# Decoder block on one core: w_out product by column half, expert choice per token tile, fp32r bias parts

### Which function is being tuned?

```python
h = rmsnorm(x, norm1_g)
u, q, k, v, qi, ki, wi, gates = split(h @ w_in)            # 1024 x 3912
y_pool = pool_mixer(u) @ w_branch_pool
y_attn = dsa(q, k, v, qi, ki, wi) @ w_branch_attn          # indexer score, top 64 keys, 8 heads
g_pool, g_attn = split(sigmoid(gates))
x = x + (g_pool * y_pool + g_attn * y_attn) @ w_out
h2 = rmsnorm(x, norm2_g)
top_val, top_idx = top_k(h2 @ router_w + router_b, 4)
comb = scatter(softmax(top_val), top_idx)                  # tokens x 32
for e in range(32):
    lin, up = split(h2 @ w1[e] + b1[e])
    act = (clip(up, -7, 7) + 1) * (min(lin, 7) * sigmoid(1.702 * min(lin, 7)))
    moe += comb[:, e:e+1] * (act @ w2[e] + b2[e])
x = x + moe
x = x + sigmoid(rmsnorm(x, ple_norm_g) @ ple_gate_w) * (p @ ple_proj_w)
return rmsnorm(x, final_g)
```

### What was edited?

- The group of the keys and values is computed second instead of fourth. The indexer's weights (8 columns) are computed together with the indexer's keys, transposed, and turned back by two transposes.
- w_out is loaded into the ring as soon as the last gate group is done, ahead of the first expert's rows; the expert's rows 4 to 7 come behind the last products with w_out, the second expert's rows 0 to 3 earlier.
- The product with w_out goes by token tile and column half, with the transposes for the router between. They read x; norm2_g is multiplied into the router's weights on GpSimd.
- Logits and choice (top 4, mask) are made per token tile, tile 0 ahead of the adds of tile 1. Slot numbers count from 1.
- The bias rows b1 lie in four blocks of 32 partitions: the first two are their rounding to fp32r, the other two the remainder, subtracted by VectorE behind the first tile's choice. One product for each output bank, with a selection of 128 rows, adds both.
- Two of the four embedding products move into the first expert; ple_proj_w is loaded in two halves.

```diff
-    GROUPS = [(C_KI, DH + NH), (C_QI, GW), (C_QI + GW, GW), (C_K, GW), (C_Q, GW), (C_Q + GW, GW),
+    GROUPS = [(C_KI, DH + NH), (C_K, GW), (C_QI, GW), (C_QI + GW, GW), (C_Q, GW), (C_Q + GW, GW),
...
+            wo_v = w_out[0].rearrange("(k p) n -> p k n", p=P)
+            for i in range(2):
+                sp.dma_start(wout_sb[:, 4 * i:4 * i + 4, :], wo_v[:, 4 * i:4 * i + 4, :]).then_inc(wout_in[i], 16)
-            for u in range(0, KD, 2):
+            for u in (0, 2):
                 load_rows(0, u)
-            wo_v = w_out[0].rearrange("(k p) n -> p k n", p=P)
             sp.wait_ge(*done("pe", "yp3"))
-            sp.dma_start(wide[:, 0:4, :], wo_v[:, 0:4, :]).then_inc(wout_in[0], 16)
+            load_odd_rows(1, 0)
             sp.wait_ge(*done("pe", "ya3"))
-            sp.dma_start(wide[:, 4:8, :], wo_v[:, 4:8, :]).then_inc(wout_in[1], 16)
+            load_odd_rows(1, 2)
             sp.wait_ge(*done("pool", "m3"))
             for u in (8, 10):
                 load_down(0, u)
             sp.wait_ge(*done("pe", "wout_low"))
-            load_odd_rows(1, 0)
-            sp.wait_ge(*done("pe", "wout1"))
-            load_odd_rows(1, 2)
-            sp.wait_ge(*done("pe", "logits"))
+            load_rows(0, 4)
+            sp.wait_ge(*done("pe", "wout3"))
+            load_rows(0, 6)
+            sp.wait_ge(*done("pe", "logits1"))
             load_row(1, 4, odd_unit[4], odd_in[4])
...
         # ScalarE, after tile 0's statistics
+                if t == 0:
+                    act.wait_ge(b1_in, 64)
+                    a.activation(b1_parts[:, :, :], b1_rows, ACT.Copy).then_inc(*tell("act", "b1_hi"))
...
         # VectorE
+            add_x1(0)
+            add_x1(1)
+            scale_x1(0)
+            scale_x1(1)
+            evacuate_turned(2, 1, h2T, 7)
+            v.tensor_copy(pick[:, :, :], half_ident[:, :, 0:1].broadcast_to([P, 2, SLOT])).then_inc(picked, 1)
+            choose(0)
+            add_x1(2)
+            scale_x1(2)
+            dve.wait_ge(*done("act", "b1_hi"))
+            v.tensor_tensor(b1_parts[DH:P, :, :], b1_rows[DH:P, :, :], b1_parts[DH:P, :, :].bitcast(f32), ALU.subtract)\
+                .then_inc(*tell("dve", "b1_lo"))
+            add_x1(3)
+            evacuate_turned(2, 3, h2T, 3)
+            scale_x1(3)
+            choose(1)
...
         # TensorE, the projections
-            for t in range(NT):
-                for k in range(KD):
-                    last = mm(bank[5][:, t * NH:(t + 1) * NH], hT[:, k, t * P:(t + 1) * P], w[:, k, DH:DH + NH],
-                              start=(k == 0), stop=(k == KD - 1))
-            last.then_inc(*tell("pe", "wi"))
-            project_T(1, 6, "qi0")
-            project_T(2, 7, "qi1")
-            w = group(3)
+            w = group(1)
             # keys, values
+            project_T(2, 6, "qi0")
+            pe.wait_ge(*done("act", "wiT"))
+            for t in range(NT):
+                last = turn_(bank[5][:, t * NH:(t + 1) * NH], wiT[:, t * P:(t + 1) * P], ident[DH:DH + NH, DH:DH + NH])
+            last.then_inc(*tell("pe", "wi"))
+            project_T(3, 7, "qi1")
...
         # TensorE, from w_out on
+            def project_out(t, n, ks):
+                for k in ks:
+                    last = mm(bank[2 + 2 * t + n][:, :], mT[:, k, t * P:(t + 1) * P], wout_sb[:, k, n * HALF:(n + 1) * HALF],
+                              start=(k == 0), stop=(k == KD - 1), skip_group_check=True)
+                return last
...
+                last = project_out(0, 0, [k])
+            last.then_inc(*tell("pe", "wout0"))
+            project_out(0, 1, range(KD)).then_inc(*tell("pe", "wout1"))
+            project_out(1, 0, low)
+            pe.wait_ge(*done("dve", "ya1"))
+            for i in range(2):
+                turn_half(2, i, 6 + i)
+            project_out(1, 0, high).then_inc(*tell("pe", "wout2"))
...
+            logits(0, range(KD)).then_inc(*tell("pe", "logits0"))
+            project_out(1, 1, low).then_inc(*tell("pe", "wout_low"))
+            turn_half(2, 2, 2)
+            project_out(1, 1, high).then_inc(*tell("pe", "wout3"))
+            logits(1, low)
+            turn_half(2, 3, 3)
+            def bias(part):
+                ps, g = part
+                mm(ps, pick[:, :, :].rearrange("p q j -> p (q j)"), b1_parts[:, g, :],
+                   start=True, stop=False, skip_group_check=True)
+            embed(0, [0])
+            logits(1, high).then_inc(*tell("pe", "logits1"))
+            embed(0, [1]).then_inc(*tell("pe", "ppj0"))
+            pe.wait_ge(*done("dve", "b1_lo"))
+            pe.wait_ge(picked, 1)
+            bias((up_ps, 1))
+            # mask1, x1d: slot numbers ("pos"); x1c: "count"
+            bias((lin_ps, 0))
+            embed(2, [0])
+            gather().then_inc(gathered, 1)
...
         # TensorE, an expert
-                for ps, q, n in w1_parts:
-                    mm(ps[q * SLOT:(q + 1) * SLOT, :], pick[:, :], b1_sb[:, n * HALF:(n + 1) * HALF],
-                       start=True, stop=False, skip_group_check=True)
+                if last_turn is not None:
+                    pe.wait_ge(picked, turn)
+                    bias((lin_ps, 0))
+                    bias((up_ps, 1))
...
+                    pe.wait_ge(proj_in[1], 16)
+                    embed(1).then_inc(*tell("pe", "ppj1"))
+                    pe.wait_ge(*done("act", "ppj0"))
+                    embed(3).then_inc(*tell("pe", "ppj3"))
+                    pe.wait_ge(*done("act", "combT"))
                     pe.wait_ge(*done("act", "ppj3"))
```

More of the change, by code:

```diff
@@ L78, in hybrid_block @@
         stream = sb("stream", [P, NSTREAM, SLOTF])
+        with ExitStack() as early:
+            early.enter_context(nc.sbuf_tensor("work_before", [P, 5120], f32))
+            b1_parts = early.enter_context(nc.sbuf_tensor("b1_parts", [P, 2, HALF], f32r))
         work = sb("work", [P, 12864])
@@ L83, in hybrid_block @@
         ident = sb("ident", [P, P])
+        pick = sb("pick", [P, 2, SLOT], f32r)
+        half_ident = sb("half_ident", [P, 2, E])
         tri = sb("tri", [P, P])
@@ L163, in hybrid_block @@
         pT = cut(6656, 512).rearrange("p (k s) -> p k s", k=2)
-        proj_sb = cut(10816, 2048).rearrange("p (k n) -> p k n", k=2)
+        proj_halves = [a.rearrange("p (k n) -> p k n", k=2) for a in (cut(10816, D), gain[:, :])]
         router_sb = cut(7168, KD * E).rearrange("p (k e) -> p k e", e=E)
@@ L492, in _ @@
             g.dma_start(router_sb[:, :, :], router_w[0].rearrange("(k p) e -> p k e", p=P)).then_inc(router_in, 16)
-            pool.wait_ge(*done("pool", "b1_zero"))
-            g.dma_start(work[0:E, 4096:4096 + 2 * F], exp_b1[0]).then_inc(b1_in, 16)
+            b1_v = exp_b1[0].rearrange("e (g q n) -> q e g n", g=2, q=2)
+            for i in range(4):
+                g.dma_start(b1_rows[E * i:E * (i + 1), :, :], b1_v[i % 2]).then_inc(b1_in, 16)
             g.memset(lpad[:, :, E:E + 4], FILL).then_inc(*tell("pool", "lpad"))
@@ L611, in _, with embedded, expert @@
                 norm_stats(2, t, square_dump)
+                if t == 0:
+                    act.wait_ge(b1_in, 64)
+                    a.activation(b1_parts[:, :, :], b1_rows, ACT.Copy).then_inc(*tell("act", "b1_hi"))
             for t in range(NT):
-                act.wait_ge(*done("dve", "nm"))
+                act.wait_ge(*done("dve", f"nm{t}"))
                 a.activation(expl[:, t, :], lpad[:, t, 0:E], ACT.Exp, bias=least[:, t:t + 1]).then_inc(*tell("act", f"rexp{t}"))
+            def embedded(i):
+                evacuate(f"ppj{i}", ppj[:, i // 2, (i % 2) * HALF:(i % 2 + 1) * HALF], bank[EMBED_BANK[i]][:, :])\
+                    .then_inc(*tell("act", f"ppj{i}"))
+            embedded(0)
             act.wait_ge(gathered, 1)
             a.activation(xg_rows, xg_ps, ACT.Copy).then_inc(xg_ready, 1)
-            evacuate("combT", combT, bank[1][0:E, 0:S]).then_inc(*tell("act", "combT"))
+            evacuate("combT", combT, bank[5][0:E, 0:S]).then_inc(*tell("act", "combT"))
             act.wait_ge(xg_turned, 1)
             a.activation(xgT, xg_ps.rearrange("p (c q j) -> p c q j", q=2, j=SLOT), ACT.Copy).then_inc(xgT_ready, 1)
[L622 to L626, removed]
+            def expert(turn, turn_next, first=False):
                 act.wait_ge(lin_ready, turn)
@@ L631, in expert @@
                 a.activation(xg_rows, xg_ps, ACT.Copy).then_inc(xg_ready, 1)
+                if first:
+                    embedded(2)
+                    embedded(1)
+                    embedded(3)
                 act.wait_ge(act_turned, turn)
@@ L635, in expert @@
                 a.activation(xgT, xg_ps.rearrange("p (c q j) -> p c q j", q=2, j=SLOT), ACT.Copy).then_inc(xgT_ready, 1)
-            expert(1, 2)
+            expert(1, 2, first=True)
             expert(2, 3)
@@ L685, in _ @@
             v = nc.vector
+            dve.wait_ge(*done("pool", "ident"))
```

(150 more changed lines are left out.)

85 lines of the change are left out of this document (38 added, 47 removed), and 18 rows, old and new, of the table STEPS.

### What did one profiled run look like?

The page is one execution under the profiler, slowest core; times in us unless marked ns, Lnnn a source line. Parts: engine busy times, 40 slices in busy tenths (PEclk is TensorE's granted clock), DMA queues, the critical chain, the costliest instruction groups (busy, mean ns, idle before and its releaser), DMA issues.

```text
span 1171.4 us, 13482 instructions
## 1 busy us (share of the span) xinstructions
PE 1126.6 (96%) x5567; PEld 502.6 (43%) x5567; DVE 262.6 (22%) x545; ACT 173.9 (15%) x281; POOL 39.5 (3%) x52
## 2 busy tenths in 40 slices
PE   9999999999999999999999999999999999999996
PEld 8999845333333333333333333333333333333345
DVE  3755113012111111111111111111111111111144
ACT  4446202100000000000000000000000000000044
POOL 0160020000000000000000000000000000000000
PEclk9999998999999999999999999999999999999999
DMA  8555874798999999999999999999999999999960
GB/s 267 175 173 176 353 267 180 283 429 325 427 427 430 427 427 426 430 429 428 427 429 427 429 427 428 426 429 429 427 426 429 428 429 427 429 426 428 429 290 37
DMA packets 51533, 437.35 MB, mean 373 GB/s; under 512 B 5141, under 2 KB 21017, under 8 KB 24601
## 3 DMA queue, kind: packets, MB, share of 16 engines
q1 hardware_dynamic: 50680, 434.18, 89.4%
q0 software_dynamic: 832, 2.89, 0.7%
HBM read 436.00 MB, written 1.05 MB: 373 GB/s over the span
## 4 chain that ended last, share of the span: by engine, by line
PE 55%; DMA 42%; DVE 1%; ACT 1%; issue 0%; SPq 0%; POOL 0%; DVEq 0%; POOLq 0%; ACTq 0%
DMA ring<-in_exp_w 41%; PE bank L1314 21%; PE bank L1348 8%; PE bank L1043 7%; PE bank L1280 2%; PE bank L1301 2%; PE bank L1251 2%; PE bank L1205 2%; PE bank L1378 2%; PE bank L1173 1%; PE bank L1162 1%; PE bank L1258 1%; PE bank L1232 1%; DMA stream<-in_w_out 1%; PE bank L1017 1%; ACT work L633 1%
## 5 line engine op out<-in xcount | busy, mean ns | idle before, releaser
L1314 PE MATMUL bank<-ring,work 128*64 128x512 f32 x1408 | 311.7, 593 | 21.6 <-DMA ring<-in_exp_w 21.6
L1348 PE MATMUL bank<-ring,work 128*64 128x512 f32 x1024 | 227.6, 597 | 6.4 <-ACT work L633 6.4
L1314 PEld LDWEIGHTS bank<-ring,work 128*64 128x64 f32 x1408 | 99.1, 137 | 228.8 <-issue 184.7
L629 ACT ACTIVATE work<-work 128x512 f32<-128x512 f32 x32 | 20.2, 630 | 765.7 <-DVE work L918 765.7
L1348 PEld LDWEIGHTS bank<-ring,work 128*64 128x64 f32 x1024 | 70.8, 137 | 141.2 <-issue 128.6
L1314 PE MATMUL bank<-stream,work 128*64 128x512 f32 x512 | 112.6, 592 | 0.0
L894 DVE COPY work<-bank 128x512 f32<-128x512 f32 x32 | 22.1, 692 | 302.1 <-PE bank L1348 302.1
L915 DVE COPY work<-ident 128x64 f32 (+1 forms) x32 | 6.2, 195 | 348.4 <-PE bank L1314 348.4
L1043 PE MATMUL bank<-parts 128*128 128x256 f32 x672 | 82.8, 286 | 0.0
L1043 PEld LDWEIGHTS bank<-parts 128*128 128x128 f32 x672 | 82.3, 195 | 0.7 <-issue 0.7
L1314 PEld LDWEIGHTS bank<-stream,work 128*64 128x64 f32 x512 | 36.7, 137 | 73.2 <-issue 73.2
(11 more groups left out here) (204 smaller groups left out, 692.0 us busy)
## 6 DMA issues: line engine op xcount, KB each, us to landing
ring<-in_exp_w SPq DMA_DIRECT2D x144, 2048.0 KB, 22.4
stream<-in_exp_w SPq DMA_DIRECT2D x32, 2048.0 KB, 27.6
work<-in_exp_w SPq DMA_DIRECT2D x16, 1024.0 KB, 33.9
ring<-in_exp_w SPq DMA_DIRECT2D x16, 1024.0 KB, 25.4
stream<-in_w_in SPq DMA_DIRECT2D x15, 1024.0 KB, 8.2
stream<-in_w_out SPq DMA_DIRECT2D x2, 2048.0 KB, 8.4
stream<-in_ple_gate_w SPq DMA_DIRECT2D x2, 2048.0 KB, 23.3
stream<-in_w_branch_pool SPq DMA_DIRECT2D x1, 2048.0 KB, 9.3
```

What stands on the lines that cost most here:

```text
L1314: last = mm(ps[q * SLOT:(q + 1) * SLOT, :], xgT[:, k % 4, k // 4, :], rows[:, n * HALF:(n + 1) * HALF], start=False, stop=(k == KD - 1), s ...
L1348: last = mm(y_ps[q * SLOT:(q + 1) * SLOT, :], actT[:, k % 4, k // 4, :], w2u[:, k % 2, q * HALF:(q + 1) * HALF], start=(k == 0), stop=(k = ...
```

### What were the times without the change?

| what | value |
|---|---|
| median of 3 runs | 1170.28 us (1170.03 to 1171.97) |
| the profiled execution's own time | 1173.14 us |
| its span | 1171.4 us |
| PE busy | 1126.6 us (96%) |
| DVE, ACT, POOL busy | 262.6, 173.9, 39.5 us |
| DMA | 437.35 MB, mean 373 GB/s |
| chain that ended last, by engine | PE 55%, DMA 42%, DVE 1%, ACT 1% |

### Did it help?

Run time went down by 0.92%.

| | before | after |
|---|---|---|
| median | 1171.12 us (4 runs, 1170.03 to 1173.46) | 1160.27 us (4 runs, 1160.0 to 1161.91) |
| span of the profiled execution | 1171.4 us | 1158.7 us |
| its own time | 1173.14 us | 1160.38 us |

The ratio is 0.9908, 95% interval 0.9895 to 0.9922: 10.8 us faster (9.1 to 12.3). The profiled execution of before took longer than its four-run median, so the spans differ by 12.7 us.

The account below looks back on a forecast made before the run. Weight transfers at 427 GB/s were taken to bound the experts, so only time won before their steady flow counts. 2.6 + 2.4 + 7.0 - 1.5 = 10.5 us gave 1159.8 us, between 1155.5 and 1165.0.

Parts of the forecast that it names:

- The limit: Stage of the 32 experts: weight transfers bind it; time won ahead of the last hold counts one for one, later time nothing.
- strongest case against itself: First expert's late rows 4 to 7 and VectorE's queue hold TensorE over 12 us; end at 1173 us; slower given 0.03.
- Projections: Indexer's weights: 3.67 us of products become two transposes of about 0.35 us, about 0.7 us comes back; 2.6 us won.
- From the branch products' end to the first expert: Products with w_out up to the first expert: 2.4 us from w_out's wait plus 7.0 us from TensorE's queue.
- the wait for w_out: Ahead of the products with w_out: w_out arrives early and TensorE's wait of 2.4 us goes.
- the queue ahead of the first expert: Between logits and first expert: embedding products of 3.55 and 1.72 us and bias of 1.87 us leave; 7.0 us counted.
- Given back: First three experts: embedding products cost 3.5 us, an evacuation wait 0.65, shorter bias wins 2.6; together 1.5 us lost.
- The choice per tile: Ahead of the first expert: makes the gather ready as early as TensorE can take it; counted within the 7.0 us.

### Why was the prediction right, and where its terms were not?

Forecast were 1159.8 us, 1155.5 to 1165.0, with a gain of 10.5 us; measured 1160.27 us, a gain of 10.8 us (9.1 to 12.3).

**The main cause.** Before the experts' weights flow steadily, the DMA engines run dry a last time, as the sync queue waits for TensorE to free a buffer; behind this last hold they run without a gap at 428 GB/s, and that flow lasts as long in both kernels (883.5 and 882.9 us from the load that ends the hold to the end of the kernel). The change brings TensorE to the product that frees this buffer, one of the third expert's with w2, 12.06 us earlier (275.83 instead of 287.89 us in the two traces), and the span shrinks by 12.7 us. Loading w_out early, alone, made the kernel before 6.0 us faster, and keys and values first with transposed indexer weights, alone, 2.1 us. If the two add up, which no run shows, they are 8.1 of the 10.8 us (the intervals are 4.1 to 7.9 and 0.4 to 3.8).

**The limit was read rightly.** The prediction said that time won ahead of the last hold counts one for one and later time not at all. With 8.04 us of idle products ahead of the first expert the changed kernel lost 8.1 us, with about 2 us of uncertainty. With its bias products four times over from the third expert on, 1.4 us more in each of 30 experts, it took 1160.09 us, as without. So the fp32r bias, the one part that acts on every expert, is worth nothing in the steady state; TensorE only waits 45.1 us for weights where it waited 21.6. The prediction's strongest case against itself was that late rows of the first expert and VectorE's queue would hold TensorE for over 12 us. That did not happen: from 130 to 240 us TensorE waited for no transfer, and its two listed waits, both for ScalarE, were 0.7 and 0.4 us.

**The terms of the sum.**

- Projections: forecast 2.6 us, 3.57 us in the two traces, 2.1 us alone (0.4 to 3.8). The 3.67 us product became 0.22 us of transposes and 0.65 us came back, as forecast; about 1.3 us of the trace's 3.57 come from the first fp32r projection, 13.08 us before and 5.75 + 5.96 after, in a stretch where the clock was 0.93 before and 1.00 after.
- From the branch products' end to the first expert: forecast 2.4 + 7.0 = 9.4 us, measured 12.14. This term was mis-sized by 2.7 us. It holds the wait for w_out, priced at its 2.4 us, and the queue ahead of the first expert, 7.0 us. With w_out loaded early alone the kernel before gained 6.0 us, some 2.6 of them at an equal clock (1168.26 and 1168.31 us against 1170.2 to 1172.05 us in the runs with a mean clock of 0.993) and the rest with a better clock; why the clock falls less then is not shown. The prediction counted TensorE's products at their durations in the trace before without asking at which clock they ran. From 188 to 198 us the granted clock there was 0.50 (1.2 GHz): an embedding product took 3.55 us, and 1.80 us at the full clock in the kernel with w_out early. By these rows ten microseconds at half clock cost about 5 us, of which the sum held only some 1.8, those in the product that it took out. Ahead of the fall TensorE had done the logits and transposes with 0.66 us of idle time in 4 us.
- Given back: forecast 1.5 us, measured 15.71 - 12.06 = 3.65. The embedding products and the evacuation cost 3.65 + 0.61 us, as forecast. But the clock of the changed kernel falls in the first expert (0.57 from 213 to 221 us): the products with the second bias b2 took 4.30 us and the first w2 products 8.78 us, where the kernel before took 3.63 and 7.84 and later experts take 7.09 with w2. That is 1.6 of the 2.1 us missed.

The second and the third miss have opposite signs, and the clock is the larger part of both. By the granted clock the execution before lost 5.0 us from 188 to 198 us and 1.7 us from 225 to 230 us (0.66); the one after lost 3.4 us, all in the first expert. By the traces the three terms make 12.06 us and not 10.5. That the measured gain of 10.8 us came within 0.3 us of the forecast is therefore luck in part: the misses partly cancel, and the clock of the kernel before varies between runs.

**What does not count.** Of the 7.0 us forecast for the queue ahead of the first expert, 5.3 us were two embedding products that only changed place. With them put back the first expert began 8.5 us later, a wait of 3.4 us for the router's weights included, and the second 1.27 us later; the kernel took 1163.18 us, 1.9 us more by the ratios, which do not part it clearly from the changed kernel. The choice per tile was taken to be the reason why the gather is ready in time; undone, it cost 0.5 us by the ratios, 2.1 by the medians and 2.6 by the spans, a size that stays open. The remainder of the bias late in VectorE's queue was not tested by itself, nor was what the queue ahead of the first expert brings alone; in the trace of the changed kernel the subtraction runs from 174.61 to 175.83 us, ahead of the add at 179.44 us, for which VectorE waited 3.61 us, so it held nobody.

On the clock, the Trainium skill says in "TensorE: Matmul & The Clock Gate", Part 1, that "the default state is throttled, and activity releases the throttle", and that the same kernel has more or fewer cold products from run to run. On the second point this case agrees: 24 runs of the kernel before had mean clocks of 0.990 (1174.93 us) to 0.995 (1168.71 us). On the first its trace adds that the clock fell at 188 us although TensorE had been busy for 3.34 of the 4 us ahead of it. On the router, its page "DMA: Bandwidth & Descriptors", section "Issuing engines are not separate DMA queues", says that transfers from all issuing engines share the 16 DMA engines. The traces fit: the router's 128 KB, issued by GpSimd, took 14.4 us beside the experts' loads of the sync queue, and 20.1 us with 512 KB more ahead of them; in the kernel before it was 15.5 us with 1 MB ahead, so the size of what stood ahead does not set the time alone.

### What carries over to other kernels?

Where a stage is bound by transfers, find the last gap of the DMA engines in which a load waits for a buffer. Here what was added ahead of it came on at the end about one for one, what was added behind it cost nothing, and work moved from one side of the first expert's start to the other hardly moved the gap. A queue that waits for buffers is no sign by itself, as it does so all the time; look whether the transfers stop. Before pricing a product, look at the granted clock of its stretch: loading w_out early removed a wait of 2.4 us and brought 6.0 us here. Compare runs at the same mean clock to tell the two apart. And ask of each predicted term whether it leaves the path or only changes its place on it.

### What did the runs show of the hardware?

A faster TensorE in a stage bound by transfers can lose clock without losing time. From 500 to 1050 us the changed kernel's granted clock was 0.98 where before it was 1.00, and its mean over the run 0.985 to 0.987; with four times the bias products the mean was back at 0.995 to 0.996 and the kernel took as long. Behind the last hold a fall cost time in these executions only where it met the last expert, where no transfer is left to hide it. In the execution with the idle products 16 products with w1 took 5.38 us at 1050.52 us, and the transfer behind them was 1.9 us shorter on the chain (23.69 instead of 25.58 us); at the last expert nothing made up for it. Its chain there, and that of the changed kernel:

```profile
1083.72 25.58 DMA ring<-in_exp_w
...
1109.34 5.32 PE bank L1372 x16
```

```profile
1076.96 25.58 DMA ring<-in_exp_w
...
1102.58 3.65 PE bank L1372 x16
```

The same 16 instructions behind the same kind of wait took 5.32 and 3.65 us. The execution with the embedding products put back shows 5.30 us at this place, so 1.65 us of its span are this and not the move.
